# Moving the gather's rows on GpSimd, the rows of x and the token positions inside a two-layer mixture-of-experts trunk

**Profile.** How to read it: one execution, slowest core, us unless ns; L and a number is a source line. 1 busy time by engine, 2 the same in 40 slices (tenths; PEclk the granted TensorE clock), 3 DMA queues, 4 the chain that set the end, 5 groups by cost and what they waited for, 6 DMA issues and landing times.

```text
span 1410.2 us, 18597 instructions
## 1 busy us (share of the span) xinstructions
PE 1264.7 (90%) x6696; PEld 982.8 (70%) x6696; DVE 1079.0 (77%) x1216; ACT 777.0 (55%) x1014; POOL 288.5 (20%) x324
## 2 busy tenths in 40 slices
PE   4999998399999999889999999999938999999985
PEld 4867666277777777558887767766726777777762
DVE  6787858688898898569956766643768888888967
ACT  3423223277777777464424555675235777777760
POOL 0112224210000000226004455445150000000020
PEclk8999998699999999999979999999958999999998
DMA  9877863199999999905403333134326999999972
GB/s 359 308 268 269 311 241 114 68 349 403 385 391 396 385 392 394 350 15 177 147 2 120 98 112 106 49 117 167 128 95 239 405 389 384 390 382 393 388 281 102
DMA packets 109644, 355.01 MB, mean 252 GB/s; under 512 B 7792, under 2 KB 16220, under 8 KB 109546
## 3 DMA queue, kind: packets, MB, share of 16 engines
q1 hardware_dynamic: 87688, 277.91, 52.5%
q0 software_dynamic: 17296, 60.38, 12.0%
q10 hardware_dynamic: 4594, 15.84, 2.8%
HBM read 329.94 MB, written 25.21 MB: 252 GB/s over the span
## 4 chain that ended last, share of the span: by engine, by line
PE 45%; issue 20%; DVE 16%; ACT 9%; DMA 6%; POOL 3%; ACTq 0%; SPq 0%; DVEq 0%; POOLq 0%
PE bank L236 10%; PE bank L237 10%; PE bank L238 10%; ACT w_hi L1272 3%; DMA ada<-in_ada_w_dram 3%; PE bank L2117 2%; DVE acc L465 2%; PE bank L2099 2%; POOL prob L2338 2%; DMA xg<-scratch_u,tok 1%; DVE w_lo L231 1%; PE bank L1219 1%; PE bank L2087 1%; DVE xt L702 1%; ACT w_hi L226 1%
## 5 line engine op out<-in xcount | busy, mean ns | idle before, releaser
L1278 DVE TENSOR_TENSOR w_lo<-raw,w_hi 128x2048 fp32r<-128x2048 f32 x189 | 436.9, 2316 | 71.4 <-ACT w_hi L1272 71.1
L1272 ACT ACTIVATE w_hi<-raw 128x2048 fp32r<-128x2048 f32 x189 | 362.5, 1919 | 85.8 <-PE bank L238 74.2
L236 PE MATMUL bank<-w_lo,xe_hi 128*128 128x512 f32 x512 | 211.7, 413 | 9.9 <-DVE xe_lo L1235 9.5
L238 PE MATMUL bank<-w_hi,xe_hi 128*128 128x512 f32 x512 | 203.4, 397 | 0.0
L237 PE MATMUL bank<-w_hi,xe_lo 128*128 128x512 f32 x512 | 203.3, 397 | 0.0
L1208 POOL DMA_INDIRECT xg<-scratch_u,tok x32 | 34.1, 1066 | 550.5 <-DVE tok L1202 549.9
L226 ACT ACTIVATE w_hi<-raw 128x2048 fp32r<-128x2048 f32 x37 | 70.6, 1911 | 110.1 <-PE bank L238 83.9
L236 PE MATMUL bank<-u_lo,w_hi 128*128 128x512 f32 x288 | 119.0, 413 | 9.0 <-DVE q L2004 4.2
L2338 POOL TENSOR_SCALAR prob<-prob,rsum,gates 128x512 f32<-128x512 f32 (+3 forms) x128 | 108.1, 857 | 91.0 <-DVE rsum L2306 91.0
L231 DVE TENSOR_TENSOR w_lo<-raw,w_hi 128x2048 fp32r<-128x2048 f32 x37 | 85.3, 2308 | 52.5 <-ACT w_hi L226 52.2
L236 PEld LDWEIGHTS bank<-w_lo,xe_hi 128*128 128x128 f32 x512 | 97.0, 189 | 40.1 <-issue 11.0
(11 more groups left out here) (318 smaller groups left out, 2415.8 us busy)
## 6 DMA issues: line engine op xcount, KB each, us to landing
raw<-in_w_gu_dram SPq DMA_DIRECT2D x128, 1024.0 KB, 7.8
raw<-in_w_down_dram SPq DMA_DIRECT2D x64, 1024.0 KB, 8.3
ada<-in_ada_w_dram POOLq DMA_DIRECT2D x48, 512.0 KB, 6.6
ada<-in_ada_w_dram SPq DMA_DIRECT2D x32, 512.0 KB, 3.7
scratch_y<-ye ACTq DMA_DIRECT2D x30, 512.0 KB, 7.6
raw<-in_conv_w_in_dram SPq DMA_DIRECT2D x12, 1024.0 KB, 13.3
mod_w<-in_ada_w_dram SPq DMA_DIRECT2D x8, 1024.0 KB, 14.1
raw<-in_w_kv_dram SPq DMA_DIRECT2D x6, 1024.0 KB, 8.8
```

Of the source, the lines that this page charges most:

```text
L236: nc.tensor.matmul(o, lh, rl, start=start, stop=False)
L238: return nc.tensor.matmul(o, lh, rh, start=False, stop=stop)
L1272: nc.scalar.activation(w_hi[:, hslot, :], raw[:, slot, :], ACT.Copy).then_inc(hi_done, 1)
L1278: nc.vector.tensor_tensor(w_lo[:, slot, :], raw[:, slot, :], w_hi[:, hslot, :].bitcast(F32), ALU.subtract).then_inc(lo_done, 1)
```

**Old kernel.**

| what | value |
|---|---|
| median of three runs | 1412.34 us (1411.29 to 1417.65) |
| the profiled execution's own time, and its span | 1411.95 us, 1410.2 us |
| share of the span: PE, DVE, ACT, POOL | 90%, 77%, 55%, 20% |
| layer 0: front and route | 205 to 270 us of the span |
| layer 0: experts, then the layer's end | 275 to 585 us, 585 to 625 us |
| layer 1: front and route, experts, end | 1003 to 1058 us, 1063 to 1374 us, 1374 to 1410 us |

**Computes.**

```python
x = layer_norm(ALPHA * x + g1 * y, ln_g[l, 0], ln_b[l, 0])    # y: the mixer's output projection
u = x * (1.0 + sc2) + sh2                                     # sc2, sh2, g1, g2: rows of 1024 made from c
y = grouped_moe(u, router_w, router_bias, w_gu[l], w_down[l])
x = layer_norm(ALPHA * x + g2 * y, ln_g[l, 1], ln_b[l, 1])
# grouped_moe: softmax over 16 experts; the best of 4 groups; top 2 inside it; weights that sum to 1;
# each token goes through its two experts: (silu(u @ w_gate) * (u @ w_up)) @ w_down
```

**Patch.**

- **POOL's rows of u** begin when the last residual of the projection is done, not when the first tile is normalised: `front_pool` gets one more wait, `proj.res.at(2 * TT)`, ahead of its loop.
- **The block split at the end of the front** (`split_hi` on ACT, `split_lo` on DVE, block b0 + 2) moves: on ACT behind the Exp of the route, on DVE behind the two token lists, at the place where the rows of x began.
- **The rows of x** move as one piece behind the last expert; the four gains come first and then the four biases, and a new wait on DVE stands behind the `If`.
- **The positions** (`places_dve`, `pass_rows`) move behind expert 0 of the same layer. The longest list is found where they stood (`longest_dve`), its integer copy goes with the positions, so that the counts of `listed` are shifted: POOL's gather of results waits for 3, where it waited for 2.
- **The loads of the second norm's rows** on POOL move from behind the third gather to behind the eight gathers of results, with the wait split: gain row after the gains, bias row after the biases.

```diff
--- before.py
+++ after.py
@@ -855,7 +855,6 @@
             part_act(act, s, TT - 2)
             turn_act(act, s.turn, u_t, TT - 1)
             part_act(act, s, TT - 1)
-            split_hi(act, b0 + 3 + NSPLIT)
         def front_dve(dve, s, proj, b0, times):
             l, ln = s.l, s.ln0
@@ -900,7 +899,6 @@
                 if i == TT - 1:
                     row_free(dve, ln.gate)
             norm_coef(dve, ln, TT - 1)
-            split_lo(dve, b0 + 3 + NSPLIT)
         def front_rows_pool(pool, s):
             l = s.l
@@ -911,7 +909,7 @@
             pool.dma_start(us[:, 1, :], scratch["mods"][mod_order.index((l, SC2)), :].partition_broadcast(P)
                            ).then_inc(s.pre_in.sem, 16)
-        def front_pool(pool, s):
+        def front_pool(pool, s, proj):
             l = s.l
             mod_stored(pool, mod_order.index((l, SH2)))
@@ -923,6 +921,7 @@
                 pool.dma_start(mod_r[KD * i:KD * (i + 1), :], src.rearrange("(k p) -> k p", p=P)).then_inc(s.pre_in.sem, 16)
             pool.dma_start(rw[:], router_w.rearrange("(k p) n -> p k n", p=P)).then_inc(s.pre_in.sem, 16)
             pool.dma_start(rbias[:], router_bias.partition_broadcast(P)).then_inc(s.pre_in.sem, 16)
+            pool.wait_ge(*proj.res.at(2 * TT))
             for i in range(TT):
                 u = us[:, i % 2, :]
                 pool.wait_ge(*s.ln0.norm.at(i + 1))
@@ -933,12 +932,14 @@
                 pool.wait_ge(*s.u_made.at(2 * i + 1))
                 nc.gpsimd.tensor_tensor(u, u, brow[:], ALU.add).then_inc(s.u_made.sem, 1)
-        def x_rows_dve(dve, s, i):
-
-            dve.wait_ge(*s.u_made.at(2 * i + 2))
-            nc.vector.tensor_tensor(xt[:, i, :], xt[:, i, :], row(("g", s.l, 0)), ALU.mult).then_inc(s.ln0.gain.sem, 1)
-            dve.wait_ge(*s.ln0.gain.at(i + 1))
-            nc.vector.tensor_tensor(xt[:, i, :], xt[:, i, :], row(("b", s.l, 0)), ALU.add).then_inc(s.ln0.done.sem, 1)
+        def x_rows_dve(dve, s):
+
+            dve.wait_ge(*s.u_made.at(2 * TT))
+            for i in range(TT):
+                nc.vector.tensor_tensor(xt[:, i, :], xt[:, i, :], row(("g", s.l, 0)), ALU.mult).then_inc(s.ln0.gain.sem, 1)
+            for i in range(TT):
+                dve.wait_ge(*s.ln0.gain.at(i + 1))
+                nc.vector.tensor_tensor(xt[:, i, :], xt[:, i, :], row(("b", s.l, 0)), ALU.add).then_inc(s.ln0.done.sem, 1)
         PAIRS = NE // 2
@@ -1134,15 +1135,16 @@
             V = nc.vector
             full = [P, TT, NE]
             for k, oh in enumerate((oh1, oh2)):
-                dve.wait_ge(*s.listed.at(1))
+                dve.wait_ge(*s.listed.at(2))
                 go(V.tensor_tensor(tmp[:], pos[:], oh[:], ALU.mult))
                 go(V.tensor_reduce(place[:, k, :], tmp[:], AX_X, ALU.add))
                 go(V.tensor_tensor(tmp[:], bc(base_e[:], full, 1), oh[:], ALU.mult))
                 go(V.tensor_reduce(base[:, k, :], tmp[:], AX_X, ALU.add))
             pass_rows(dve)
-            V.tensor_reduce(longest[:], bank[5][:, TT * NE:(TT + 1) * NE], AX_X, ALU.max).then_inc(s.listed.sem, 1)
-            dve.wait_ge(*s.listed.at(2))
             V.tensor_copy(longest_u[:], longest[:]).then_inc(s.listed.sem, 1)
+
+        def longest_dve(dve, s):
+            nc.vector.tensor_reduce(longest[:], bank[5][:, TT * NE:(TT + 1) * NE], AX_X, ALU.max).then_inc(s.listed.sem, 1)
         def pass_rows(dve):
@@ -1382,6 +1384,8 @@
             if not last:
                 for i in range(5, 9):
                     step_lo(dve, s, pair, p, i)
+            if isinstance(pair, int) and e == 0:
+                places_dve(dve, s)
         def begin_pe(pe, s):
@@ -1556,25 +1560,28 @@
                 gather(pool, s, e // 2, e % 2)
                 if e == 2:
                     row_load(pool, ("mod", s.l, G2))
-                    pool.wait_ge(*s.ln0.done.at(TT))
-                    row_free(pool, ("g", s.l, 0), ("b", s.l, 0))
-                    row_load(pool, ("g", s.l, 1))
-                    row_load(pool, ("b", s.l, 1))
             for p in range(2):
                 pool.wait_ge(*s.y_out[p].at(16 * (PAIRS - p)))
-            pool.wait_ge(*s.listed.at(2))
+            pool.wait_ge(*s.listed.at(3))
             pool.wait_ge(stored, 16 * DEPTH)
             for i in range(TT):
                 for k in range(2):
                     pool.indirect_dma_start(out=yg[2 * i + k][:], out_offset=None, in_=s.y[:, :],
                                             in_offset=bass.IndirectOffsetOnAxis(ap=yrow[:, k, i:i + 1], axis=0)
                                             ).then_inc(s.yg_in[i].sem, 16)
+            pool.wait_ge(*s.ln0.gain.at(TT))
+            row_free(pool, ("g", s.l, 0))
+            row_load(pool, ("g", s.l, 1))
+            pool.wait_ge(*s.ln0.done.at(TT))
+            row_free(pool, ("b", s.l, 0))
+            row_load(pool, ("b", s.l, 1))
             if s.l == 0:
                 norm_rows_pool(pool, s.ln, turn_x)
         def moe_act(act, s):
             act.wait_ge(*s.exp_in.at(1))
             nc.scalar.activation(aff[:], aff[:], ACT.Exp).then_inc(s.expd.sem, 1)
+            split_hi(act, s.b0 + 2)
             rows_act(act, s, 0, 0)
             begin_act(act, s)
             all_experts(act, expert_act, s)
@@ -1595,15 +1602,14 @@
             one_hot(dve, s, 0, 1)
             list_dve(dve, s, 0, 0)
             list_dve(dve, s, 0, 1)
-            x_rows_dve(dve, s, 0)
-            x_rows_dve(dve, s, 1)
+            split_lo(dve, s.b0 + 2)
             rows_dve(dve, s, 0, 0)
-            x_rows_dve(dve, s, 2)
-            x_rows_dve(dve, s, 3)
-            places_dve(dve, s)
+            longest_dve(dve, s)
             begin_dve(dve, s)
             all_experts(dve, expert_dve, s)
+            x_rows_dve(dve, s)
             over_dve(dve, s)
+            dve.wait_ge(*s.ln0.done.at(TT))
             step_lo(dve, s, PAIRS - 1, 1, 4)
             wait_row(dve, s.ln.gate)
             for i in range(TT):
@@ -2456,7 +2462,7 @@
             attention_pool(pool)
             pool.wait_ge(att_v, 5 * KD)
             front_rows_pool(pool, moes[1])
-            front_pool(pool, moes[1])
+            front_pool(pool, moes[1], wo)
         def att_sp(sp):
             load_block(sp, B_KVG[1] + 1, kv[3])
@@ -2524,7 +2530,7 @@
             front_rows_pool(pool, moes[0])
             ada_loads(pool, ada_a, 7)
             pool.wait_ge(blk_used, N_CIN)
-            front_pool(pool, moes[0])
+            front_pool(pool, moes[0], cout)
             moe_pool(pool, moes[0])
             att_pool(pool)
             moe_pool(pool, moes[1])
```

**After the run.** The kernel needs nearly the same time, 0.27% more.

The changed kernel takes 1415.95 us (median of 20 runs, 1412.97 to 1421.18) beside 1412.26 for the kernel before (20 runs, 1407.92 to 1417.65): a ratio of 1.0027, 95% interval 1.0018 to 1.0037. That is 3.7 us more, real, and within the 0.5% that counts as no change. The forecast was 1418.1. The profiled execution took 1415.09 us with a span of 1413.4, 3.15 us longer than the span before.

What follows compares the result with a forecast made beforehand. Bounds: DVE's chain in the front, disturbed by POOL, DVE late in the route, PE among the experts. Terms of +2.1 (layer 0) and +3.7 (layer 1), together +5.8, took 1412.3 to 1418.1 us; range 1414 to 1421, 8 in 10 1407 to 1422.5.

Steps and rivals of the forecast that it cites:

- Rivals A: Route: its small instructions slip past POOL, so the 6.9 us gain stays whole in each layer; 1405.1 us, chance 0.12.
- C: Expert 1: PE is held by late blocks anyway, so the positions find cover; 1413.6 us, chance 0.12.
- D: Gathers: DVE's two-input instructions do not hold them, so those terms go; 1414.0 us, chance 0.08.
- Rival B: Layer 1's last norm, line 640: bias row lands late, adding 3.0 to 5.9 us; 1421.1 to 1424.0 us, chance 0.12.
- Front and route: Up to the token lists: route could start 6.9 us earlier, but POOL's rows hold its instructions; -0.4 us each layer.
- First gather: Behind the token lists: DVE's block split holds POOL's gather longer than a row of x did; +1.0 us each layer.
- Positions: Between expert 0's last split and expert 1's xe_lo: 3.9 us of work makes PE wait; +3.5 us each layer.
- Expert 0: Start of the experts: DVE comes free, waits of 0.9 and 0.3 go, 0.2 comes back; -1.0 us each layer.
- The burst's waits: Experts 1 and 2: PE's waits for blocks landing late behind a load burst go; -2.5 us layer 0, -2.0 layer 1.
- The clock: Behind PE's new wait in expert 1: granted clock falls, costing 0 to 1.7 us; taken as +1.0 each layer.
- Layer ends: Behind the last expert: gathers of results held by the rows of x, 2.3 us each; layer 0's first combine +0.5 us.
- +1.6: Layer 1's end: bias row, issued second behind the gathers, lands after DVE wants it; +1.6 us, from 0 to 7.5.

Runs made afterwards that it cites:

- e3: Changed kernel with DVE's split of block b0 + 2 behind the first xe_lo instead of ahead of it: 1412.74 us, ratio 1.0003 to the kernel before.
- e1: Changed kernel without POOL's added wait for the last residual: 1414.39 us, ratio 1.0003 to the kernel before.
- e6: e2 with two more broadcast rows loaded into idle tiles behind the third gather: 1409.87 us, ratio 0.9980 to the kernel before.
- e2: Changed kernel with the positions back ahead of the first two expert splits: 1405.83 us, ratio 0.9942 to the kernel before.
- e10: Changed kernel with the positions still in expert 0, but ahead of the splits of steps 5 to 8: 1417.51 us, ratio 1.0020 to the kernel before.
- e11: Changed kernel with the second norm's gain row loaded ahead of the last two gathers of results: 1416.67 us, ratio 1.0028 to the kernel before.
- e12: e7 with POOL's third gather of results issued only when the first pair has landed: 1410.72 us, ratio 0.9983 to the kernel before.
- e9: Changed kernel with positions right behind the token lists, plus DVE instead of POOL making the rows of u for tiles 1 to 3: 1394.57 us, ratio 0.9857.
- e8: Changed kernel with positions behind the token lists, rows of x in DVE's gaps around the first xe_lo, second norm's rows loaded behind the ninth gather: 1408.35 us.
- e7: e2 with the rows of x back around the first xe_lo and the second norm's rows loaded behind the third gather: 1409.14 us, ratio 0.9973.

**Why the prediction was right, and where its terms were off.**

- **Direction and size.** The mechanism forecast is the one that happened, and +5.8 was 2 to 3 us too much. Rivals A (the route's instructions were held), C (the positions found no cover: 3.65 us of wait, and without them 10 us less) and D (e3) fell. Rival B fell: 0.84 us, not over 3. That the sum came this near is luck in part: the route gained 2.1 us more than forecast, and stretches that no term speaks of differ by -1.1, +0.6, +0.4 and +0.2.
- **Front and route**, predicted -0.4, measured -1.8 and -1.1. POOL's start came as worked out. In layer 1 so did the steps, `aff` with POOL's sixth, `bia` with the seventh, `pairs` with the eighth. There the sum set the end of the hold against the start of `pairs` in the rows, though all three are done soon after the hold ends (0.4 us), and POOL ended 0.3 earlier than worked out. In layer 0 the step that failed is where DVE meets POOL. The logits were put 20.9 us behind the fifth residual, with PE as slow as in the rows of before, where its clock was at 1.2 GHz for 10.2 us. After the change it was at 2.4 GHz in layer 0, they were out after 19.1, and `aff` was through with POOL's fifth. That is one POOL instruction of 2.4 less, of which `ohg`, held for 1.71 in its place, takes back 1.5. A term for the clock stands only at expert 1, none in the front.
- **What gained there** is the block split's move, not the release. e1, which in this stage has the move alone, stands at 36.0, the kernel before at 39.2 and 39.4. The release without the move was not run.
- **First gather**, +1.0: measured +1.1 in both layers, and e3 shows the cause.
- **Positions**, +3.5: measured 3.65. **Expert 0**, -1.0: 0.9 and 0.3 went, 0.5 came. Layer 0's row of the table holds besides a wait of 0.5 us for a late gather, which no term had.
- **The burst's waits**, -2.5 and -2.0: by e6 against e2 they are worth 2.0 and 1.4 us up to the eighth expert. They went as predicted, but I had given two reasons, PE's lateness and the rows that left the burst; e2, where PE is not late, has no such wait either, so the second is enough.
- **The clock**, +1.0 with a bound of 1.7. Ten such waits stand in the profiles of the changed kernel, e1, e3, e10 and e11. Behind them the clock was at 1.2 GHz for 0, 3.4 or 6.8 us, 3.7 on average, so up to 1.9 us each with 3.4 as the bound. The bound was too low. In the profiled execution the term was 1.7 and 0; that this comes near the 2.0 of the sum is luck.
- **Layer ends**, +0.5: wrong in sign. The step that failed is "held as above": the first two gathers took 0.94 each, since the first began just ahead of the rows of x (579.11 and 579.21) and the second as the first of them ended (580.35 and 580.42); only the three behind them were held. With those three later, the first pair landed 5.4 us behind its second issue, where PE could start 8.2 behind it before, and PE's wait of 1.3 is gone; e12 shows that gathers kept away let the pair land sooner. It is no rule for held gathers: in e10 the first two were held (1.89, 1.97), and PE waited 1.52. The stage got shorter by only 0.3; the clock was at 1.2 GHz for 6.8 us there instead of 3.4. **+1.6** for the bias row: right in mechanism, 0.84 measured, since the row was issued 0.5 us earlier against the combine than worked out and landed 7.0 us behind, not 7.5.

Open is what decides between 0, 3.4 and 6.8 us at 1.2 GHz behind one and the same wait; no run here tells it apart. So is what makes it fall early in some fronts. Some 1 us of the total (the other experts, the stretch between the layers) and the -1.1 ahead of layer 0's front have no cause that I can show.

**What to carry to other kernels.**

Before you move work into an engine's queue, find the next instruction behind it that another engine waits for: in a tight loop 4 us of small work cost PE 3.65 us at one place and 3.2 at another, and nothing in a gap between two stages. When two engines hold each other up, moving the work in time only moves the stall (-3.6 in the front, +5 to 6 in the route); giving it to the engine that is idle removed it (e9). Count a broadcast row in bytes on the queues: two of them (1 MB) beside the experts' blocks cost 1.4 to 2.8 us in each layer at both places tried (e6, e8). And compare a stage only between executions whose granted clock did the same in it.

**What the runs showed of the hardware.**

- An indirect DMA's issue is held by a long two-input instruction on DVE: 2.91 us beside the split, 1.06 without it, 1.05 beside a row of instructions of 0.2 us.
- Of DVE's small instructions with two SBUF inputs, each that depends on the one before waited for its own POOL instruction while POOL worked (2.39 for 0.23 us of work), but of three independent ones only the first waited (2.25, then 0.19 and 0.18).
- A granted clock of 0.60 instead of 1.00 on average made the logits 2.4 us later (21.5 instead of 19.1 us behind the fifth residual), but the stage only 0.9 longer: DVE met POOL's sixth to eighth instruction instead of its fifth to eighth.
- With eight gathers issued 1.24 us apart PE could start 9.5 us behind the second issue (e7, 574.76 to 584.31); with the first pair alone, that pair had landed 5.1 us behind it.
